# Block inversion of a gated linear recurrence: the second product of every level also crosses the partition halves, and the first products share one pair of banks

## The chip, the cores and the metric

One core of one Trainium2 chip runs the whole program. The metric is the device time of one execution in microseconds (us). Engines are named as in the profile: PE is TensorE (PEld its weight loads), ACT is ScalarE, DVE is VectorE, POOL is GpSimd, SP is SyncE, which issues most of the DMAs.

## The reference, cut to what matters

The model is one sequence of 256 tokens with 1024 features in float32 through a first block (a spatial gating mixer, an MLP, an RWKV-7 mixer, an MLP) and a second one (attention and pooling, then a mixture of experts). The change lies in the RWKV-7 mixer, whose recurrence over the tokens is

```python
def step(S, inp):
    r_t, w_t, k_t, v_t, kk_t, kka_t = inp
    sa = jnp.einsum('bhvk,bhk->bhv', S, -kk_t)
    S = (S * w_t[:, :, None, :] + sa[..., None] * kka_t[:, :, None, :]
         + v_t[..., None] * k_t[:, :, None, :])
    y = jnp.einsum('bhvk,bhk->bhv', S, r_t)
    return S, y
```

with 16 heads of 64 features.

## The kernel before: a chunked recurrence with a levelled inversion

The kernel is written engine by engine, each with its own instruction list, and semaphores between them. The recurrence is computed in 4 chunks of 64 tokens. Within a chunk each token's correction depends on the earlier ones, which is a unit triangular system of 64 x 64 for each head and chunk: 16 heads x 4 chunks. Two chunks share the 128 partitions: the lower half (partitions 0 to 63) holds the even chunk, the upper half the odd one. A pair of chunks is a tile t, 0 or 1.

The systems are inverted by blocks that double. `r_Y` holds the inverse (transposed) and begins with the inverses of the 2 x 2 diagonal blocks. Level lv, from 1 to 5, joins blocks of 2^lv to blocks of twice the size:

- the first product, `q_part`, line 2515, is Q = (the part of the matrix that this level joins, `r_level`) times (the odd blocks of Y), into PSUM;
- ScalarE copies it to `r_Q` (`product_q`, lines 969 to 971);
- the second product, `y_part` on TensorE, line 2527, is X times Q, where X is Y transposed;
- VectorE adds it to the odd blocks of Y (`y_part` on VectorE, line 1606), and in levels 1 to 4 transposes the new Y to X in blocks (line 1540). In level 1 it also reduces a piece of the values (`beside`, line 1596).

The work of a level is cut into 4 units: unit i is tile i // 2 and the eight heads of parity i % 2. A product of a unit is 16 matmuls of 64 x 64 weights by 32 columns, one for each head and half; in float32 each shows as two records in the trace, so a product is 32 records. The first product already sends head n // 2 = 0, 2, 4, 6 of the unit from each half to the same half, and heads 1, 3, 5, 7 from each half to the other one, into another bank, so that its matmuls go round all four combinations of half read and half written; ScalarE's copies at 970 and 971 bring the crossed ones back. The second product goes from each half to the same half only.

PSUM has 8 banks. The first product uses banks i % 2 and 4 + i % 2, the second bank 2 + i % 2, and banks 6 and 7 take turns for other work. That other work stands between the products, one piece `other(i)` behind each unit, with its copy on ScalarE: transposes of two inputs in levels 1 and 2 (line 2440, copies at 980 and 985), gate features in level 3 (line 2454, copy at 990), transposes for the bonus in level 4 (line 2468, copies at 997, two for a piece), and a masked product with the values in level 5 (line 2481, copy at 1002). The order in which TensorE issues all this is written out by hand at lines 2532 to 2543, ScalarE's at 1007 to 1014. GpSimd meanwhile makes the masks of the levels and of three matrices (lines 640 and 674). Behind level 5 the scan starts with line 2567, which waits for the inverse, for the last copy of the other work (`turned`) and for GpSimd's masks.

Of the kernel before, what the change touches and what calls it, by code (L numbers as in the profile page):

```python
# [23 lines left out]
ALU = mybir.AluOpType  # L24
# [3 lines left out]
P = 128  # L28
# [7 lines left out]
CH = 64  # L36
# [129 lines left out]
def build(nc, a, out):  # L166

    with ExitStack() as ctx:
        sems = {}

        def sem(name):
            if name not in sems:
                sems[name] = ctx.enter_context(nc.semaphore(name))
            return sems[name]
# [97 lines left out]
        r_M, r_Y, r_Aak, r_Ark, r_Arb = heads(1), heads(2), heads(3), heads(4), heads(6)  # L272
# [412 lines left out]
        def _(act):  # L685
# [176 lines left out]
            def rwkv():  # L862
# [101 lines left out]
                def product_q(lv, i):  # L964

                    act.wait_ge(sem("invQ_mm"), 4 * (lv - 1) + i + 1)
                    src, other_half = (ps[:, bank, 0:8 * CH // 2].rearrange("p (h s) -> p h s", h=8)
                                       for bank in (i % 2, 4 + i % 2))
                    act.activation(r_Q[:, i, 0::2, :], src[:, 0::2, :], ACT.Copy)
                    act.activation(r_Q[0:CH, i, 1::2, :], other_half[CH:2 * CH, 1::2, :], ACT.Copy)  # L970
                    act.activation(r_Q[CH:2 * CH, i, 1::2, :], other_half[0:CH, 1::2, :], ACT.Copy).then_inc(sem("invQ"), 1)
# [32 lines left out]
                for q in range(4):  # L1004
                    turned_bt(q)
                for lv, other in ((1, turned_kt), (2, turned_at), (3, gate), (4, bonus_part), (5, turned_U)):
                    product_q(lv, 0)
                    product_q(lv, 1)
                    other(0)
                    product_q(lv, 2)  # L1010
                    other(1)
                    product_q(lv, 3)
                    other(2)
                    other(3)

                for b in range(8):
                    t, q = b // 4, b % 4
# [180 lines left out]
        def _(dve):  # L1198
# [224 lines left out]
            def rwkv():  # L1423
# [102 lines left out]
                def blocks(ap, lv, odd):  # L1526

                    return ap.rearrange("p h (b two s) -> p h b two s", two=2, s=2 ** lv)[:, :, :, odd, :]
# [47 lines left out]
                def packed(bank, lv):  # L1576

                    return ps[:, bank, 0:8 * CH // 2].rearrange("p (h b s) -> p h b s", h=8, s=2 ** lv)
# [21 lines left out]
                for lv in range(1, 6):  # L1600
                    def y_part(i):
                        t, g = i // 2, i % 2
                        dve.wait_ge(sem("invY_mm"), 4 * (lv - 1) + i + 1)
                        for rows in ((slice(0, P),) if lv < 5 else (slice(0, CH // 2), slice(CH, 3 * CH // 2))):
                            y = blocks(r_Y[rows, t, g::2, :], lv, 1)
                            ins = dve.tensor_tensor(y, packed(2 + g, lv)[rows], y, ALU.add)
                        ins.then_inc(sem("invY"), 1)
                        if lv < 5:
                            dve.wait_ge(sem("invY"), 4 * (lv - 1) + i + 1)
                            transposed_blocks(i)  # L1610
                    for i in range(4):
                        y_part(i)
                        beside(lv, i)
# [469 lines left out]
        def _(pe):  # L2083
# [242 lines left out]
            def rwkv():  # L2326
# [174 lines left out]
                def blocks(ap, lv, odd):  # L2501

                    return ap.rearrange("p (b two s) -> p b two s", two=2, s=2 ** lv)[:, :, odd, :]
                pe.wait_ge(sem("mat_done"), 10)
                for lv in range(1, 6):
                    def q_part(i):
                        if lv > 1:
                            pe.wait_ge(sem("invY"), 4 * (lv - 2) + i + 1)
                        else:
                            pe.wait_ge(sem("mat_done"), i // 2 * 4 + 4)  # L2510
                        if lv < 5:
                            pe.wait_ge(sem("level_masked"), 2 * (lv - 1) + i // 2 + 3)
                        for n, (h, rows, at) in enumerate(unit_blocks(i)):
                            to = slice(CH, 2 * CH) if (n + n // 2) % 2 else slice(0, CH)
                            ins = pe.matmul(ps[to, i % 2 if n // 2 % 2 == 0 else 4 + i % 2, at], r_level[lv][rows, i // 2, h, :],  # L2515
                                            blocks(r_Y[rows, i // 2, h, :], lv, 1), start=True, stop=True)
                        ins.then_inc(sem("invQ_mm"), 1)

                    def y_part(i):
                        pe.wait_ge(sem("invQ"), 4 * (lv - 1) + i + 1)  # L2520
                        pe.wait_ge(sem("invX"), 4 * (lv - 1) + i + 1)
                        if lv > 1 or i >= 2:
                            pe.wait_ge(sem("invY"), 4 * (lv - 1) + i - 1)
                        else:
                            pe.wait_ge(sem("mat_done"), 12)
                        for n, (h, rows, at) in enumerate(unit_blocks(i)):
                            ins = pe.matmul(ps[rows, 2 + i % 2, at], r_X[rows, i // 2, h, :],  # L2527
                                            r_Q[rows, i, n // 2, :], start=True, stop=True)
                        ins.then_inc(sem("invY_mm"), 1)
                    other = (None, lambda q: token_major(r_kt, q), lambda q: token_major(r_at, q), gate_features,  # L2530
                             bonus_features, masked_values)[lv]
                    q_part(0)
                    q_part(1)
                    other(0)
                    y_part(0)
                    q_part(2)
                    y_part(1)
                    other(1)
                    q_part(3)
                    y_part(2)  # L2540
                    other(2)
                    y_part(3)
                    other(3)

                def chunk(c):

# [6 lines left out]
                for b in range(8):  # L2553
                    t, q = b // 4, b % 4
                    if q == 0:
                        pe.wait_ge(sem("invY"), 18 + 2 * t)
                        pe.wait_ge(sem("turned"), 24)
                        pe.wait_ge(sem("mat_masked"), 3)
                    for i in range(4):
                        h = 4 * q + i  # L2560
                        for c in (2 * t, 2 * t + 1):
                            _, rows, _ = chunk(c)
                            if c == 0:
                                o, right = ps[rows, (b + 4) % 8, P * i + CH:P * (i + 1)], r_AU[rows, t, h, 1, :]
                            else:
                                o, right = ps[rows, (b + 4) % 8, P * i:P * (i + 1)], r_AU[rows, t, h, :, :]
                            ins = pe.matmul(o, r_Y[rows, t, h, :], right, start=True, stop=True)  # L2567
                    ins.then_inc(sem("PS_mm"), 1)
# [473 lines left out]
```

## Time and profile before

| | us |
|---|---|
| median of 3 runs | 1090.72 (1090.68 to 1092.61) |
| the profiled execution | 1090.02 |
| its span in the trace | 1088.2 |
| PE busy | 1021.2, 94% of the span |
| ACT busy | 479.3, 44% |
| DVE busy | 469.6, 43% |
| POOL busy | 413.9, 38% |

The time of the profiled execution holds its span and 1.8 us around it. The five levels lie between 455.44 and 502.02 us from the start of the span, that is, in slices 17 to 19 of the 40 in which the page shows the busy tenths. Busy shares are of the whole span; the rows further down are cut to the levels. A start in the timeline is the start of the first instruction of a merged group, and its length reaches to the end of the last. The ends of matmuls are modelled: products that follow each other overlap in the timeline, and the chain of waits, which counts each microsecond once, shows what one adds.

### The profile page before, as it was taken

The page shows a single profiled execution, that of the slowest core. Times are in us where ns is not written, and L with a number is a line of the kernel's source. Part 1 is how long each engine was busy: PE and PEld are TensorE (multiplying, and loading weights), DVE is VectorE, ACT ScalarE, POOL GpSimd, SP SyncE. Part 2 cuts the span into 40 slices and gives each one's busy share as a digit, 9 for nine tenths or more (in the row PEclk, how much of TensorE's full clock was granted, in tenths as well). Part 3 has the DMA queues.
Part 4 walks back from the last instruction along what each step waited for, and adds up shares of the span by engine and source line. Part 5 has one row for each costly group of instructions (what it writes and reads, how often), then busy time and mean ns, then how long its engine had stood idle before and what let it go on. Part 6 is the DMA issues. An engine that isn't in the chain of part 4 may idle for free.

```text
span 1088.2 us, 21087 instructions
## 1 busy us (share of the span) xinstructions
PE 1021.2 (94%) x9117; PEld 848.6 (78%) x9130; DVE 469.6 (43%) x710; ACT 479.3 (44%) x722; POOL 413.9 (38%) x331
## 2 busy tenths in 40 slices
PE   8999999999999999999899999999999999966665
PEld 6799889998998998789789999998878755533332
DVE  4042431111115679652567877877533452111103
ACT  6445344556457676565155444343654321210012
POOL 1889876889995232691100000000665100000000
PEclk9999999999999999999999999999999999988889
DMA  9855556555553444000279897978546989999995
GB/s 352 287 165 192 193 166 183 192 175 192 193 193 117 131 177 146 3 4 4 79 270 325 313 343 277 329 259 283 204 156 226 419 316 420 420 421 420 421 419 213
DMA packets 104867, 261.16 MB, mean 240 GB/s; under 512 B 6432, under 2 KB 61088, under 8 KB 91472
## 3 DMA queue, kind: packets, MB, share of 16 engines
q1 hardware_dynamic: 99424, 249.78, 62.4%
q10 hardware_dynamic: 5360, 10.17, 2.8%
q8 instruction: 65, 1.06, 0.4%
q14 instruction: 18, 0.15, 0.0%
HBM read 258.88 MB, written 1.05 MB: 239 GB/s over the span
## 4 chain that ended last, share of the span: by engine, by line
PE 76%; DMA 12%; DVE 5%; issue 2%; ACT 2%; SPq 2%; POOL 1%; ACTq 0%; DVEq 0%; POOLq 0%
PE ps L2086 19%; PE ps L2088 18%; PE ps L2087 18%; DMA ring<-in_w_expert_down 9%; DMA arena<-in_w_expert_down 2%; PE ps L2949 2%; PE ps L2527 2%; SPq L586 1%; POOL wlo L612 1%; PE ps L2853 1%; PE ps L2515 1%; PE ps L2880 1%; PE ps L2307 1%; PE ps L2891 1%; PE ps L2567 1%
## 5 line engine op out<-in xcount | busy, mean ns | idle before, releaser
L612 POOL TENSOR_TENSOR wlo<-raw,whi 128x512 fp32r<-128x512 f32 x288 | 368.3, 1321 | 406.5 <-DVE diag L1222 243.1
L2086 PE MATMUL ps<-Hh,whi 128*128 128x256 f32 x832 | 237.2, 285 | 1.6 <-DVE Hl L1745 1.6
L2087 PE MATMUL ps<-Hl,whi 128*128 128x256 f32 x832 | 235.4, 283 | 0.0
L2088 PE MATMUL ps<-Hh,wlo 128*128 128x256 f32 x832 | 235.4, 283 | 0.0
L699 ACT ACTIVATE whi<-raw 128x2048 fp32r<-128x2048 f32 x114 | 215.5, 1909 | 25.5 <-PE ps L2088 20.4
L2086 PEld LDWEIGHTS ps<-Hh,whi 128*128 128x128 f32 x832 | 159.7, 192 | 1.5 <-issue 1.0
L2087 PEld LDWEIGHTS ps<-Hl,whi 128*128 128x128 f32 x832 | 159.6, 192 | 0.9 <-issue 0.2
L2088 PEld LDWEIGHTS ps<-Hh,wlo 128*128 128x128 f32 x832 | 159.6, 192 | 0.0
L2086 PE MATMUL ps<-whi,Fh 128*128 128x512 f32 x256 | 100.2, 391 | 0.0
L2087 PE MATMUL ps<-wlo,Fh 128*128 128x512 f32 x256 | 99.8, 390 | 0.0
L2088 PE MATMUL ps<-whi,Fl 128*128 128x512 f32 x256 | 99.7, 389 | 0.0
L1353 DVE TENSOR_TENSOR ps<-ps,arena 128x512 f32<-128x512 f32 x32 | 22.3, 697 | 172.3 <-ACT arena L828 172.3
L828 ACT ACTIVATE arena<-ps 128x512 f32<-128x512 f32 x32 | 19.1, 597 | 164.0 <-PE ps L2088 164.0
L1368 DVE TENSOR_TENSOR wlo<-raw,whi 128x2048 fp32r<-128x2048 f32 x31 | 70.8, 2285 | 9.1 <-ACT whi L699 9.1
L2880 PE MATMUL ps<-ring,arena 128*32 128x256 f32 x544 | 58.0, 418 | 7.1 <-DMA ring<-in_w_expert_gate 6.2
L2880 PE MATMUL ps<-arena 128*32 128x256 f32 x288 | 50.0, 412 | 10.3 <-DMA ring<-in_w_expert_gate 9.6
L2088 PEld LDWEIGHTS ps<-whi,Fl 128*128 128x128 f32 x256 | 48.1, 188 | 10.2
L2086 PEld LDWEIGHTS ps<-whi,Fh 128*128 128x128 f32 x256 | 48.2, 188 | 9.5
L2087 PEld LDWEIGHTS ps<-wlo,Fh 128*128 128x128 f32 x256 | 48.1, 188 | 9.3
L1161 ACT ACTIVATE arena<-ps 128x256 f32<-128x256 f32 x8 | 3.1, 384 | 114.3 <-PE ps L2880 114.3
L2086 PE MATMUL ps<-whi,Hh 128*128 128x512 f32 x128 | 51.3, 400 | 2.2 <-DVE wlo L1268 0.9
L2088 PE MATMUL ps<-whi,Hl 128*128 128x512 f32 x128 | 49.9, 390 | 0.0
(420 smaller groups left out, 1748.4 us busy)
## 6 DMA issues: line engine op xcount, KB each, us to landing
raw<-in_ffn_w SPq DMA_DIRECT2D x64, 1024.0 KB, 5.2
arena<-in_w_ada SPq DMA_DIRECT2D x24, 1024.0 KB, 7.0
ring<-in_w_expert_up SPq DMA_DIRECT2D x19, 1024.0 KB, 26.3
ring<-in_w_expert_gate SPq DMA_DIRECT2D x18, 1024.0 KB, 21.9
ring<-in_w_expert_down SPq DMA_DIRECT2D x17, 1024.0 KB, 25.8
raw<-in_sgu_w_in SPq DMA_DIRECT2D x16, 1024.0 KB, 7.8
raw<-in_rwkv_w_rkv SPq DMA_DIRECT2D x12, 1024.0 KB, 5.0
arena<-in_w_expert_up SPq DMA_DIRECT2D x11, 1024.0 KB, 25.5
```

Source lines behind the costliest of these rows:

```text
L586: sp.dma_start(expert_place(STEPS - 1, 2, b).rearrange("p (k n) -> p k n", k=2)[:, :, at], rows[:, :, at]).then_inc(sem("w_in_half" if hal ...
L612: ins = pool.tensor_tensor(wlo[n % RING][:, at], raw[n % RING][:, at], whi[n % RING][:, at].bitcast(F32), ALU.subtract)
L699: act.activation(whi[n % RING][:, :], raw[n % RING][:, :], ACT.Copy).then_inc(hi_done, 1)
L828: act.activation(r, ps[:, 4 + j, :], ACT.Relu).then_inc(sem("ffn_relu"), 1)
L1353: dve.tensor_tensor(hidden, hidden, r, ALU.mult).then_inc(sem("ffn_sq"), 1)
L1368: dve.tensor_tensor(wlo[n % RING][:, :], raw[n % RING][:, :], whi[n % RING][:, :].bitcast(F32), ALU.subtract).then_inc(lo_vector, 1)
L2086: pe.matmul(o, sh, mh, start=start, stop=False, skip_group_check=True)
L2087: pe.matmul(o, sh, ml, start=False, stop=False, skip_group_check=True)
L2088: return pe.matmul(o, sl, mh, start=False, stop=stop, skip_group_check=True)
L2527: ins = pe.matmul(ps[rows, 2 + i % 2, at], r_X[rows, i // 2, h, :], r_Q[rows, i, n // 2, :], start=True, stop=True)
L2880: ins = pe.matmul(ps[CAP * b:CAP * (b + 1), 6 + j, 0:DE], picked[step % 2][:, k, CAP * b:CAP * (b + 1)], w[:, k, :], start=k == 0, stop=k ...
L2949: ins = pe.matmul(ps[CAP * b:CAP * (b + 1), 4 + half, :], e_hidT[:, k, CAP * b:CAP * (b + 1)], w[:, k, 512 * half:512 * (half + 1)], start ...
```

## The change

The second product now sends its matmuls as the first does: heads 0, 2, 4, 6 of the unit to the same half, into bank 2 + i % 2, heads 1, 3, 5, 7 to the other half, into bank 4 + i % 2. VectorE's add of a unit becomes three in levels 1 to 4: one over all partitions for the straight heads, and for the crossed ones two over 64 partitions, each reading the other half of PSUM; in level 5, where only half the rows are needed, two become four. Banks 4 and 5 are taken from the first product, which uses banks 0 and 1 in every unit and so waits until ScalarE has copied the unit before. The order on TensorE and ScalarE is a plain round of units, and the scan's products wait for the whole inverse at once.

```diff
 # ScalarE
                     src, other_half = (ps[:, bank, 0:8 * CH // 2].rearrange("p (h s) -> p h s", h=8)
-                                       for bank in (i % 2, 4 + i % 2))
+                                       for bank in (0, 1))
...
                 for lv, other in ((1, turned_kt), (2, turned_at), (3, gate), (4, bonus_part), (5, turned_U)):
-                    product_q(lv, 0)
-                    product_q(lv, 1)
-                    other(0)
-                    product_q(lv, 2)
-                    other(1)
-                    product_q(lv, 3)
-                    other(2)
-                    other(3)
+                    for i in range(4):
+                        product_q(lv, i)
+                        other(i)
 # VectorE
                         dve.wait_ge(sem("invY_mm"), 4 * (lv - 1) + i + 1)
-                        for rows in ((slice(0, P),) if lv < 5 else (slice(0, CH // 2), slice(CH, 3 * CH // 2))):
-                            y = blocks(r_Y[rows, t, g::2, :], lv, 1)
-                            ins = dve.tensor_tensor(y, packed(2 + g, lv)[rows], y, ALU.add)
+                        low_half, high_half = ((slice(0, CH), slice(CH, 2 * CH)) if lv < 5 else
+                                               (slice(0, CH // 2), slice(CH, 3 * CH // 2)))
+                        for rows in ((slice(0, P),) if lv < 5 else (low_half, high_half)):
+                            y = blocks(r_Y[rows, t, g::4, :], lv, 1)
+                            dve.tensor_tensor(y, packed(2 + g, lv)[rows, 0::2], y, ALU.add)
+                        for rows, other in ((low_half, high_half), (high_half, low_half)):
+                            y = blocks(r_Y[rows, t, g + 2::4, :], lv, 1)
+                            ins = dve.tensor_tensor(y, packed(4 + g, lv)[other, 1::2], y, ALU.add)
                         ins.then_inc(sem("invY"), 1)
 # TensorE
+                        if lv > 1 or i > 0:
+                            pe.wait_ge(sem("invQ"), 4 * (lv - 1) + i)
...
-                            ins = pe.matmul(ps[to, i % 2 if n // 2 % 2 == 0 else 4 + i % 2, at], r_level[lv][rows, i // 2, h, :],
+                            ins = pe.matmul(ps[to, n // 2 % 2, at], r_level[lv][rows, i // 2, h, :],
...
                         for n, (h, rows, at) in enumerate(unit_blocks(i)):
-                            ins = pe.matmul(ps[rows, 2 + i % 2, at], r_X[rows, i // 2, h, :],
+                            to = slice(CH, 2 * CH) if (n + n // 2) % 2 else slice(0, CH)
+                            ins = pe.matmul(ps[to, 2 + i % 2 + 2 * (n // 2 % 2), at], r_X[rows, i // 2, h, :],
                                             r_Q[rows, i, n // 2, :], start=True, stop=True)
...
                     q_part(0)
-                    q_part(1)
-                    other(0)
-                    y_part(0)
-                    q_part(2)
-                    y_part(1)
-                    other(1)
-                    q_part(3)
-                    y_part(2)
-                    other(2)
-                    y_part(3)
-                    other(3)
+                    for i in range(4):
+                        other(i)
+                        if i < 3:
+                            q_part(i + 1)
+                        y_part(i)
...
-                        pe.wait_ge(sem("invY"), 18 + 2 * t)
+                        pe.wait_ge(sem("invY"), 20)
```

TensorE in level 1, before (2515 is the first product, 2527 the second, 2440 the other work; here each matmul counts once):

```order
L2515 MATMUL ps<-arena,wkv_80 64x32 x32
L2440 MATMUL ps<-cst,arena 128x128 x4
L2527 MATMUL ps<-wkv_84,wkv_85 64x32 x16
L2515 MATMUL ps<-arena,wkv_80 64x32 x16
L2527 MATMUL ps<-wkv_84,wkv_85 64x32 x16
L2440 MATMUL ps<-cst,arena 128x128 x4
```

and now (2517 is the first product, 2530 the second):

```order
L2517 MATMUL ps<-arena,wkv_80 64x32 x16
L2440 MATMUL ps<-cst,arena 128x128 x4
L2517 MATMUL ps<-arena,wkv_80 64x32 x16
L2530 MATMUL ps<-wkv_84,wkv_85 64x32 x16
L2440 MATMUL ps<-cst,arena 128x128 x4
L2517 MATMUL ps<-arena,wkv_80 64x32 x16
L2530 MATMUL ps<-wkv_84,wkv_85 64x32 x16
```

A level used to open with the first products of two units; now it opens with one, the other work follows, and then every unit is first product, second product, other work.

VectorE in level 1, one unit before:

```order
L1606 TENSOR_TENSOR arena<-ps,arena 128x8x16x2 [waits invY_mm]
L1540 STREAM_TRANSPOSE wkv_85<-arena 128x8x64 [waits invY]
L1596 TENSOR_REDUCE small<-arena 128x8
L1606 TENSOR_TENSOR arena<-ps,arena 128x8x16x2 [waits invY_mm]
L1540 STREAM_TRANSPOSE wkv_85<-arena 128x8x64 [waits invY]
```

and now:

```order
L1603 TENSOR_TENSOR arena<-ps,arena 128x4x16x2 [waits invY_mm]
L1606 TENSOR_TENSOR arena<-ps,arena 64x4x16x2 x2
L1535 STREAM_TRANSPOSE wkv_85<-arena 128x8x64 [waits invY]
L1591 TENSOR_REDUCE small<-arena 128x8
L1603 TENSOR_TENSOR arena<-ps,arena 128x4x16x2 [waits invY_mm]
```

One add became three, each of half the columns, and the transpose waits for the last of them.

TensorE at the end of level 5, before (2481 is the other work, 2567 the scan's first product):

```order
L2527 MATMUL ps<-wkv_84,wkv_85 64x32 [waits invY,invX,invQ]
L2527 MATMUL ps<-wkv_84,wkv_85 64x32 x15
L2481 MATMUL ps<-arena 64x64 [waits turned]
L2481 MATMUL ps<-arena 64x64 x15
L2567 MATMUL ps<-wkvAU,arena 64x64 [waits mat_masked,turned,invY]
```

and now:

```order
L2481 MATMUL ps<-arena 64x64 [waits turned]
L2481 MATMUL ps<-arena 64x64 x15
L2530 MATMUL ps<-wkv_84,wkv_85 64x32 [waits invY,invX,invQ]
L2530 MATMUL ps<-wkv_84,wkv_85 64x32 x15
L2564 MATMUL ps<-wkvAU,arena 64x64 [waits mat_masked,turned,invY]
```

The last second product now stands behind the last other work, next to the scan that needs it.

## Rows read from the trace of the kernel before

**Rows 1.** Busy time by stretch: levels 1 to 5 (stretch, length, engines' busy, clock)

```profile
455.44:463.87 8.43, 8.43 (x274) 7.60 (x273) 6.30 (x13) 5.78 (x17) 8.43 (x9) 1.00 0.02 5
463.87:472.30 8.43, 8.43 (x274) 7.59 (x273) 5.12 (x10) 5.67 (x16) 8.25 (x9) 1.00 0.01 4
472.30:482.63 10.33, 10.33 (x274) 8.63 (x273) 5.02 (x9) 5.67 (x16) 10.33 (x10) 1.00 0.01 3
482.63:491.06 8.43, 8.43 (x274) 7.60 (x273) 4.07 (x9) 6.29 (x19) 7.31 (x6) 1.00 0.02 4
491.06:502.02 10.96, 9.96 (x385) 9.69 (x385) 4.04 (x9) 6.29 (x18) 0.00 (x0) 1.00 0.02 5
```

**Rows 2.** Chain of waits, pieces of levels 1 and 5 (start, us, what)

```profile
448.85 2.02 PE ps L2422 x64
...
460.19 0.60 PE ps L2515 x32
460.79 0.92 PE ps L2527 x32
...
492.19 0.95 PE ps L2481 x32
```

**Rows 3.** Timeline, end of level 1 into level 2, and one copy of level 4

```profile
462.23 1.12 PE L2527 MATMUL ps<-wkv,wkv 64*64 64x32 f32 x32
...
463.28 0.66 PE L2440 MATMUL ps<-cst,arena 128*128 128x128 f32 x4
...
463.87 1.14 PE L2515 MATMUL ps<-arena,wkv 64*64 64x32 f32 x64
463.97 0.60 ACT L980 ACTIVATE arena<-ps 128x512 f32<-128x512 f32 x1 [1.04 <-PE ps L2440]
...
464.60 0.28 ACT L969 ACTIVATE wkv<-ps 128x128 f32<-128x128 f32 x1
...
464.93 0.66 PE L2440 MATMUL ps<-cst,arena 128*128 128x128 f32 x4
...
465.52 1.06 PE L2527 MATMUL ps<-wkv,wkv 64*64 64x32 f32 x30
...
485.10 0.84 ACT L997 ACTIVATE wkv<-ps,col 128x256 f32<-128x256 f32 x2
```

**Rows 4.** Groups of VectorE's instructions by shape (busy, mean ns)

```profile
L1606 DVE TENSOR_TENSOR arena<-ps,arena 128x256 f32<-128x256 f32 x16 | 6.8, 423 | 14.6 <-PE ps L2527 14.5
...
L1858 DVE TENSOR_TENSOR arena<-arena 128x128 f32<-128x128 f32 x2 | 0.6, 293 | 0.1
```

**Rows 5.** Timeline of VectorE: a unit of level 1, two adds of the scan

```profile
461.76 0.42 DVE L1606 TENSOR_TENSOR arena<-ps,arena 128x256 f32<-128x256 f32 x1
...
462.86 0.64 DVE L1596 TENSOR_REDUCE small<-arena 128x8 f32<-128x512 f32 x1
...
463.42 0.41 DVE L1606 TENSOR_TENSOR arena<-ps,arena 128x256 f32<-128x256 f32 x1
...
517.19 0.43 DVE L1629 TENSOR_TENSOR arena<-ps,arena 128x256 f32<-128x256 f32 x1 [2.54 <-PE ps L2604]
...
517.53 0.41 DVE L1630 TENSOR_TENSOR arena<-ps,cst 128x256 f32<-128x256 f32 x1
```

**Rows 6.** Timeline: GpSimd's last masks, and the end of level 5

```profile
481.26 8.68 POOL L674 TENSOR_TENSOR arena<-arena,cst 128x512 f32<-128x512 f32 x7
...
500.06 0.25 PE L2481 MATMUL ps<-arena 64*64 64x64 f32 x1
...
500.37 0.85 DVE L1606 TENSOR_TENSOR arena<-ps,arena 32x256 f32<-32x256 f32 x2 [1.14 <-PE ps L2527]
501.33 0.60 ACT L1002 ACTIVATE wkvAU<-ps 128x512 f32<-128x512 f32 x1 [1.27 <-PE ps L2481]
501.99 6.99 PEld L2567 LDWEIGHTS ps<-wkvAU,arena 64*64 64x64 f32 x128 [0.84 <-DVE arena L1606]
```

**Rows 7.** Busy time by stretch: one in which the clock fell

```profile
860.00:880.00 20.00, 18.76 (x126) 12.62 (x127) 14.75 (x61) 8.56 (x22) 0.00 (x0) 0.91 0.78 320
```

**Rows 8.** Waits of SyncE's DMA queue (us in total, times, longest)

```profile
SPq L569 <- PE ps L2880: 24.1, 11, 9.2
```

## The prediction

> **What bounds the kernel now.** I read the page first: one execution spans 1088.2 us (the table of times), and TensorE works through nearly all of it. The change touches one stretch, the five levels of the inversion, so next comes the table by level: the levels last 8.43, 8.43, 10.33, 8.43 and 10.96 us, 46.6 us in all, TensorE is busy all the time in the first four, and its granted clock is 1.00, the level of 2.4 GHz [rows 1]. In the chain of waits every piece of levels 1 to 4 is TensorE's. A unit's first product (32 records, L2515) takes 0.60 us there right behind other work, its second product (32 records of the same 64x32 form, L2527) 0.92 us [rows 2]. In the timeline the second product standing alone takes 1.05 us up to the next other work, that work 0.59, and the two first products at a level's start 1.06 [rows 3]. So a product in the stream costs 0.47 (first) or 0.93 (second), and each change between 64-row products and 128-row work some 0.13. A unit is 0.47 + 0.93 + 0.13 + 0.59 = 2.12 us, four of them 8.5: the level. Level 3 is 1.90 longer, so its other work takes 0.475 more, 1.06; level 5's takes 0.95 without a switch, as it is 64-row work [rows 2]. Whatever shortens the second product shortens the level, as long as the copies of ScalarE and the adds of VectorE keep up.
>
> **The faster second product.** The first product sends its 16 matmuls round all four combinations of input half and output half, the second only to two (half to its own half). The change gives the second the first's pattern, of the same shapes, so I take 0.47 instead of 0.93: 0.46 off each of 20 units, 9.2 us if nothing else waits. An earlier product of this kernel that uses all four combinations, L2422, has 64 records of 128 columns in 2.02 us, 31.6 ns each [rows 2]: four times the columns at the second product's price, which speaks for combinations, not operands, as what sets it.
>
> **The shared pair of banks.** The first product of unit i+1 now waits until ScalarE has copied unit i. From the start of a first product to its first copy it is 464.60 - 463.87 = 0.73 us, from there through three copies to the next product 465.52 - 464.60 = 0.92 [rows 3]: a first product can start 1.65 us behind the one before. (That copy also had to wait for ScalarE, free at 463.97 + 0.60; without that it would be 0.47 and the 0.25 between a product's last issue and its reader, below, so the same.) Inside a level TensorE has 0.47 + 0.47 + 0.13 + 0.59 = 1.66 to do meanwhile, so nothing shows. At a level's start there is no second product between first products 0 and 1: work of 0.47 + 0.13 + 0.59 = 1.19 against 1.65, so 0.46 us idle in levels 1, 2 and 4, none in level 3, 0.23 in level 5. Behind a first product ScalarE also copies the other work: 0.69 us after it starts [rows 3] and 0.63 long, so it is done at 1.07 + 0.69 + 0.63 = 2.39, just when the next first product (1.66 + 0.73) is there. In level 4 the copy is 0.84 long [rows 3], 0.24 more over two units of waiting, 0.1 a unit, 0.3 us in the level. Queued behind a waiting first product are the second product and everything later on TensorE, so these waits count in full.
>
> **VectorE's adds.** One add of 256 columns (423 ns [rows 4]) becomes one of 128 columns on all partitions and two on 64, which read the other half. No row has an add that reads another half than it writes. The nearest is 128 columns, 293 ns [rows 4]. Adds on the same partitions overlap: L1630 starts 0.34 after L1629, which is 0.43 long [rows 5]; the two adds of level 5, which start at partitions 0 and 64, do not: 0.85 for two [rows 6]. The three start at different partitions, so I take 0.30 each, 0.90 in all, 0.48 more than before. The bounds are 0.21 (as if they overlapped) and 0.43 (as if half the columns saved nothing). The Trainium skill, VectorE: DVE Perf Modes, section Two Vector instructions with no wait between them, says that an instruction whose input or output starts in another quadrant than the last one's is held until the earlier ones are finished; the level 5 pair agrees. Without that rule the sum would take the 0.21, and come out 0.5 us lower.
> A unit of VectorE in level 1 is now 463.42 - 461.76 = 1.66 us, of which the reduce's 0.56 is missing in later levels [rows 5]; it becomes 2.14 and 1.58. TensorE brings units every 1.65, so VectorE falls behind by 0.5 a unit in level 1, 1.9 us at its end. The add of a unit starts 463.42 - 462.23 = 1.19 behind the start of its second product [rows 3, 5], 0.25 behind the end of its issue. The second product of unit i+2 needs unit i's adds (bank and sum): of two units (3.3) 0.47 + 0.25 + 0.95 are used, 1.6 is slack. So the last second product of level 2 slips by 0.2, and then VectorE holds its place. POOL's masks, wanted behind level 5, end at 481.26 + 8.68 = 489.94 [rows 6]; the new end is 495.1, so they stay hidden.
>
> **The end.** Before, the last other work starts at 500.06, its copy at 501.33, and the scan's products at 501.99 [rows 6]: 1.93 us. Now a second product is last: 0.47, then 0.25 to VectorE's start, four adds 1.20, and 0.06, as from the copy's end to TensorE: 1.98.
>
> **The sum,** each from first product 0 to the next level's. Level 1: 1.65 + 3 x 1.66 + 0.47 = 7.10, saves 1.33. Level 2: the same + 0.2 = 7.30, saves 1.13. Level 3: 1.66 + 3 x 2.13 + 0.47 = 8.52, saves 1.81. Level 4: 7.41, saves 1.02. Level 5: 1.65 + 3 x 1.89 + 1.98 = 9.30 of 10.96, saves 1.66. Together 6.9 us, not 9.2. What follows waits for this end through TensorE, ScalarE and VectorE; SyncE's expert loads wait for TensorE as well [rows 8], so they move along. The profiled execution took 1090.02 us, 0.7 under the median of 1090.72; it would take 1083.1, and the median **1083.8 us**. A measurement of this kernel tells some 0.2% (2.2 us) from no change.
>
> **Rivals.**
> A, the forecast: 1083.8, own range 1082.0 to 1085.3 (adds of 0.21 to 0.36). Chance 0.70.
> B, VectorE paces the levels: each add costs 0.43. A unit is 2.53 in level 1 and 1.97 later, so the first two levels take its pace, 18.0 us instead of 14.4, and the end takes 0.5 more; level 3 catches up 0.8. It saves 3.6: 1087.1. For it: the 32-partition adds of level 5 cost as much as those of 128, so something fixed is in them. Against: the 293 ns row. The Trainium skill, TensorEngine Tiling (Array Packing), section PSUM Bottleneck, warns that the copying out of PSUM may bound once tiling has sped TensorE up; this rival and the 0.46 waits are how it would look here. 0.15.
> C, the second product is no faster. Then a level is 1.65 + 3 x 2.12 + 0.93 = 8.94, 0.5 over today's in levels 1, 2, 4, nothing in 3, 0.2 in 5: 1.7 us slower, 1092.4, still within 0.2%. The Trainium skill, TensorE: Matmul & The Clock Gate, section Packing small matmuls, says that a weight load overlaps a running matmul only where the row group differs; both products already alternate the row half at each matmul, so by that rule alone crossing brings nothing. Against: 0.47 and 0.93 for equal row orders [rows 2]. 0.05.
> D, slower: an add that reads the other half costs more than about 0.62 us. Levels 1 to 4 hold 32 such adds; VectorE's other work there is 4 x 1.54 + 12 x 0.98 = 17.9 us. At 0.55 each it equals the 35.6 us of now; above 0.62 the kernel is over 2.2 us slower; at 0.70 some 5, 1096. For it: no row excludes it. Against: ScalarE's two crossing copies fit with the straight one into 0.92 us [rows 3]. 0.05.
> E, given back: 1090.7, as the expert loads or a lower clock take the gain. For it: the granted clock is 0.91 in a stretch with TensorE busy 18.76 of 20 us [rows 7]. Against: it was 1.00 beside 1.0 us of idling in level 5 [rows 1], and what is new is some 1.5 us at the end and 0.46 at three places. 0.05.
>
> **The numbers.** Faster by over 0.2% are A and B, 0.85; the same C and E, 0.10; slower D, 0.05. The range takes in A and B, 0.85: 1082.0 to 1087.4.
>
> **What would show it.** Second product in the chain 0.47 per 32 records; a wait of about 0.46 for ScalarE's L971 before the second first product of levels 1, 2 and 4; VectorE's three adds of about 0.29 back to back and 2.14 us a unit in level 1; levels of 7.1, 7.3, 8.5, 7.4 and 9.3 us; all that follows 6.9 us earlier. A second product of 0.9 would make it wrong, as would TensorE waiting for VectorE in more than one place, or a lower clock.

## The result, and the profile after

The changed kernel takes 1088.17 us (median of 20 runs, 1086.91 to 1092.37), the kernel before beside it 1090.51 (20 runs, 1089.56 to 1092.84). The ratio is 0.9981, with a 95% interval of 0.9973 to 0.9988: 2.1 us faster, where 6.9 were forecast. The profiled execution took 1088.97 us, its span 1087.1, which is 1.1 less than before. The levels, cut from first product 0 to first product 0 as in [rows 1]:

```profile
455.44:462.81 7.37, 6.85 (x270) 5.90 (x269) 5.26 (x13) 6.37 (x18) 7.37 (x8) 1.00 0.02 6
462.81:471.89 9.08, 7.36 (x291) 6.35 (x284) 8.15 (x22) 5.68 (x17) 8.90 (x9) 0.96 0.02 5
471.89:481.63 9.74, 9.74 (x284) 7.74 (x281) 6.40 (x17) 5.43 (x16) 9.74 (x10) 0.86 0.02 4
481.63:489.38 7.75, 6.97 (x288) 5.95 (x281) 5.86 (x16) 6.25 (x20) 7.75 (x7) 1.00 0.02 4
489.38:501.14 11.76, 8.30 (x400) 7.82 (x392) 6.71 (x21) 5.94 (x18) 0.60 (x1) 1.00 0.01 4
```

They are 45.7 us together instead of 46.6. Levels 1 and 4 came down by 1.06 and 0.68. Level 3 came down by 0.59, with some of it at a lower clock. Levels 2 and 5 are longer than before, by 0.65 and 0.80, although TensorE is busy only 8.30 us of the last, against 9.96 before. In levels 2 and 3 the granted clock is below 1. The chain of waits (start, us, what) says what lies between the pieces:

```profile
457.12 0.67 PE ps L2517 x32
457.79 0.47 PE ps L2530 x32
458.25 0.59 PE ps L2440 x4
...
468.60 0.36 PE ps L2530 x25
468.96 1.31 issue
470.27 0.32 PE ps L2530 x7
...
471.17 1.01 PE ps L2530 x32
472.18 0.85 PE ps L2517 x32
473.03 1.83 PE ps L2454 x4
...
490.05 0.36 PE ps L2481 x10
490.41 0.55 issue
...
493.77 0.68 issue
...
496.97 0.93 issue
497.89 0.56 PE ps L2530 x25
...
500.21 0.29 DVE arena L1603
500.51 0.28 DVE arena L1606
500.81 0.29 DVE arena L1606
501.15 1.85 PE ps L2564 x25
```

The second product (now L2530) takes 0.47 us for its 32 records, just as forecast, against 0.92 in [rows 2]. But TensorE stops in the middle of products, once after 25 of 32 records for 1.31 us, and "issue" says that it waits for no semaphore there. These pauses are 0.10, 1.31, 0.32, 0.55, 0.68 and 0.93: 3.9 us. The pieces of [rows 2] have none of them; the whole chain of before has one in the middle of a product, 0.27 in level 5. And from 471.2 to 474.8 every piece is longer (1.01 for 0.60, 0.85 for 0.47, 1.83 for 1.06): 1.6 us by these three. The table of stretches of 1 us shows why, the clock being the third number from the end:

```profile
470.00:471.00 1.00, 0.73 (x11) 0.62 (x11) 0.37 (x3) 0.00 (x0) 0.90 (x2) 1.00 0.00 0
471.00:472.00 1.00, 1.00 (x38) 0.91 (x37) 0.95 (x3) 0.60 (x1) 0.92 (x2) 0.57 0.06 16
472.00:473.00 1.00, 1.00 (x41) 0.94 (x37) 0.97 (x4) 0.00 (x0) 1.00 (x2) 0.50 0.00 0
...
475.00:476.00 1.00, 1.00 (x65) 0.96 (x58) 0.01 (x1) 0.96 (x3) 1.00 (x2) 1.00 0.00 0
```

The clock went from 2.4 to 1.2 GHz for some 3.5 us, right behind the pause of 1.31. VectorE is as forecast: this is its timeline in level 1, to be held against [rows 5].

```profile
458.38 0.29 DVE L1603 TENSOR_TENSOR arena<-ps,arena 128x128 f32<-128x128 f32 x1 [1.99 <-PE ps L2530]
458.69 0.59 DVE L1606 TENSOR_TENSOR arena<-ps,arena 64x128 f32<-64x128 f32 x2
459.31 0.71 DVE L1535 STREAM_TRANSPOSE wkv<-arena 128x512 f32<-128x512 f32 x1
...
460.51 0.28 DVE L1603 TENSOR_TENSOR arena<-ps,arena 128x128 f32<-128x128 f32 x1
```

Three adds of 0.28 to 0.30 back to back, a unit every 460.51 - 458.38 = 2.13 us. So neither the product nor the adds took the gain. What did is in the DMA part of the page. For the stretch from 489 to 500 us it has one queue:

```profile
q8 instruction: 3, 0.05, 1.5%
```

The profile calls what queue 8 moves instructions: 0.05 MB in three packets, 16 KB each. Its packets and the pauses in the after trace, with the number of TensorE's first record behind the pause (matmuls, weight loads and semaphore instructions counted from the program's start):

```
block fetched (us)    pause of TensorE     record   mod 256
460.18 to 461.13      462.43 to 462.53     6833     177
467.95 to 468.83      468.96 to 470.27     7345     177
485.18 to 486.14      487.18 to 487.50     8369     177
488.72 to 489.68      490.41 to 490.96     8625     177
492.20 to 493.14      493.77 to 494.45     8881     177
495.62 to 496.49      496.97 to 497.89     9137     177
```

All six stand at the same place modulo 256, whatever instruction is there: a second product, other work, a first product. TensorE goes on 1.3 to 1.4 us after the block's data are in, and the fetch of the next block starts 1.0 to 1.2 us after that (behind the border in level 2 that TensorE passes at 465.99 without a pause, 2.0, which is why the block for 468.96 is late). I call this theory S, the supply: a block of 256 instructions is fetched only when TensorE passes into the one before it, so the shortest round is about 1.2 + 0.95 + 1.35 = 3.5 us for 256 instructions, 13.5 ns each. A unit of levels 1 to 4 is 64 + 64 + 8 = 136 records (a float32 matmul is two loads and two matmuls), one of level 5 is 192. At the unit times of the prediction a block lasted 256/136 x 2.12 = 4.0 us before, over 3.5, and 256/136 x 1.66 = 3.1 after, under it. In level 5 it was 256/192 x 2.35 = 3.1 before, which is where the one pause of 0.27 stood, and 2.5 after.

### The profile page after: what moved, and what is told of

Read it like the earlier page. It is cut to its first block, busy times and chain, and to the rows that moved or that the text cites. A ratio compares the mean times of both kernels' runs of the same rounds, so it can differ in the third digit from the quotient of the medians.

```text
span 1087.1 us, 21144 instructions
## 1 busy us (share of the span) xinstructions
PE 1017.5 (94%) x9130; PEld 842.0 (77%) x9130; DVE 477.5 (44%) x750; ACT 479.2 (44%) x722; POOL 413.8 (38%) x331
## 3 DMA queue, kind: packets, MB, share of 16 engines
q8 instruction: 65, 1.06, 0.4%
## 4 chain that ended last, share of the span: by engine, by line
PE 76%; DMA 11%; DVE 5%; issue 2%; ACT 2%; SPq 2%; POOL 1%; ACTq 0%; DVEq 0%; POOLq 0%
PE ps L2086 19%; PE ps L2088 18%; PE ps L2087 18%; DMA ring<-in_w_expert_down 9%; DMA arena<-in_w_expert_down 2%; PE ps L2946 2%; SPq L586 1%; POOL wlo L612 1%; PE ps L2517 1%; PE ps L2850 1%; PE ps L2530 1%; PE ps L2877 1%; PE ps L2307 1%; PE ps L2888 1%; PE ps L2170 1%
## 5 line engine op out<-in xcount | busy, mean ns | idle before, releaser
L2877 PE MATMUL ps<-arena 128*32 128x256 f32 x288 | 50.2, 419 | 10.2 <-DMA ring<-in_w_expert_gate 9.7
L2088 PEld LDWEIGHTS ps<-whi,Fl 128*128 128x128 f32 x256 | 48.1, 188 | 10.2
```

Source lines behind the costliest of these rows:

```text
L2088: return pe.matmul(o, sl, mh, start=False, stop=stop, skip_group_check=True)
L2877: ins = pe.matmul(ps[CAP * b:CAP * (b + 1), 6 + j, 0:DE], picked[step % 2][:, k, CAP * b:CAP * (b + 1)], w[:, k, :], start=k == 0, stop=k ...
```

## The experiments

The rivals to S: **B**, VectorE or ScalarE paces the levels (the prediction's own); **P**, products that cross into four quadrants hold each other up in PSUM; and the lower clock as the whole loss.

**The second product straight again.** Banks of the first product and the order of work stay as changed.

```diff
-                            ins = pe.matmul(ps[to, 2 + i % 2 + 2 * (n // 2 % 2), at], r_X[rows, i // 2, h, :],
+                            ins = pe.matmul(ps[rows, 2 + i % 2, at], r_X[rows, i // 2, h, :],
 # VectorE: back to one add (two in level 5)
```

> The changed kernel with its second product put back in the straight form (both halves stay, whole adds on VectorE); first products, their shared banks and the order of the work stay as changed. Theory S (TensorE is starved of instructions: it gets a block of 256 about every 3.45 us, 13.5 ns each, so a unit of 136 instructions cannot go below 1.83 us): the second product takes 0.93 again, a unit of levels 1, 2 and 4 has 2.1 us of work and hides the fetches, so no stall of over 0.2 us stands in levels 1 to 4, the granted clock stays at full speed, and the levels come to 8.9, 8.9, 10.6, 8.9 and 11.3 (the shared banks leave a gap of about 0.46 at each level's start). Rival B (VectorE or ScalarE paces the levels): with one add per unit instead of three the units are shorter than in the changed kernel, levels of about 7.5 and 9.5. Rival P (products that cross halves into four quadrants hold each other up in PSUM): the stalls go too, but in proportion to the products, and level 5 comes back to 10.96 or less.

Levels of 8.84, 8.93, 10.35, 8.93 and 11.44 us, clock 1.00, 1093.36 us in all, ratio 1.0017 (1.0005 to 1.0029):

```profile
456.09:464.93 8.84, 8.42 (x271) 7.54 (x270) 5.63 (x11) 6.38 (x18) 8.36 (x9) 1.00 0.02 5
```

No pause in levels 1 to 4, and one in level 5, of 0.41 us, at record 9137, the place of the last one in the changed kernel. The levels are not the 7.5 and 9.5 us that B expected. The run by itself does not refute B, as the product grew by 0.46 too. B falls by the chain of the changed kernel above, in which neither VectorE nor ScalarE has a piece before the end of level 5. P is left, as the crossing of the second product went with the pauses. The run also prices the shared banks by themselves: 0.4 to 0.5 us in levels 1, 2 and 4 and none in 3, as the prediction had worked out. Level 5 is 0.48 longer too, where 0.2 was forecast, but the pause of 0.41 is in it. This kernel is close to the prediction's rival C, 1.7 us slower, and came out 1.9 slower by the ratio.

**Satisfied waits ahead of each product,** in the changed kernel and in the one before, one execution each.

```diff
+                        for _ in range(8):
+                            pe.wait_ge(sem("mat_done"), 10)
                         for n, (h, rows, at) in enumerate(unit_blocks(i)):
```

> The changed kernel with 8 waits that are long satisfied ahead of each first and each second product (16 more instructions per unit, 320 in all, no more matmuls). Theory S: 16 x 13.5 ns = 0.22 us per unit where TensorE lives from one block of instructions to the next: levels 1, 2 and 4 grow by 0.7 to 0.9 us each, level 5 by 0.8 to 0.9, level 3 (152 instructions, 2.05 us against 2.12 of work) by at most 0.4; about 3 us in all, and the number of fetched blocks goes up by one. Rival (the stalls have to do with the products, VectorE or PSUM): a satisfied wait costs its own 10 to 20 ns at most wherever it stands, and then as much in the kernel before as here; or nothing in either.

> The kernel before with the same 8 satisfied waits ahead of each first and each second product (16 more instructions per unit). Theory S: a unit of levels 1 to 4 has 2.12 us of TensorE work and 152 instructions are fetched in 2.05, so levels 1 to 4 grow by at most 0.3 us each; level 5 (208 instructions, 2.81 us to fetch against 2.35 of work) grows by 0.8. Rival: the same cost per unit in all levels and the same as in the changed kernel with these waits.

Both expectations missed. The changed kernel came to 1097.05 us, the one before to 1103.11; levels 8.1, 9.9, 10.5, 10.8 and 12.9 (a stretch of lower clock in levels 4 and 5 among it), and 9.4, 9.4, 11.1, 9.3 and 12.0. The eight waits became four records, not eight, and took 0.13 to 0.20 us a product in TensorE's own stream, in the kernel before as well (levels 0.7 to 1.1 longer). So a satisfied wait is not a cheap filler, and the pair tells nothing of S by its times. It does by its places: with more records ahead, the pause at record 7345 no longer stood in level 2's second product but after 29 records of a first product of level 2, and five others again at 177 modulo 256. The borders had moved against the products, and the pauses with the borders.

**Longer work with few instructions.**

```diff
                     def product(bank):
+                        pe.matmul(bank, zeros, zero_cols, start=True, stop=True)
 # in gate_features (level 3) and masked_values (level 5)
```

> The changed kernel with one more matmul of zeros (bf16, 128x128 by 128x512, two instructions) ahead of each piece of other work in levels 3 and 5, into the bank that the piece then overwrites. Theory S: its 0.25 to 0.4 us are TensorE work with hardly an instruction, so level 5, which waits for instructions, hides them (grows by 0 to 0.4 us in all), and level 3, where work and fetch are near each other, grows by 0.6 to 1.4. Rival (TensorE's own pace, or VectorE behind it, sets the levels): both levels grow alike, by 1.0 to 1.6. Also looked at: whether the lower granted clock at the start of level 3 comes back.

One execution: level 3 took 9.26 us, level 5 12.66. In the chain the extra matmul and the gate work take 0.32 + 0.86 instead of 1.06, so the added work is only 0.12 a unit in level 3; beside the 8.79 of the repetition below that is just its 0.47, less than the 0.6 that was the least expected. In level 5 the piece grew from 0.96 to 1.40, 1.8 us in all, the level by 0.35 to 0.9 against three traces of the changed kernel, and its pauses (0.45, 0.16 and 0.53) fell from between 2.2 and 2.7 us to 1.1. So half or more of the added work went into the pauses, less than S expected, and neither theory's growth was met. The lower clock did not come back.

**Half the instructions, the same columns.** This was to decide between S and P: the second product as 16 bf16 matmuls of zeros with twice the columns, which cross as before. The inverse is not computed.

```diff
-                            ins = pe.matmul(ps[to, 2 + i % 2 + 2 * (n // 2 % 2), at], r_X[rows, i // 2, h, :],
-                                            r_Q[rows, i, n // 2, :], start=True, stop=True)
+                            wide = slice(at.start, at.start + CH)
+                            ins = pe.matmul(ps[to, 2 + i % 2 + 2 * (n // 2 % 2), wide], zeros[rows, 0:CH],
+                                            zero_cols[rows, 0:CH], start=True, stop=True)
```

> The changed kernel with each fp32 matmul of the second product (64x32, two weight loads and two matmuls) replaced by one bf16 matmul of zeros with 64 columns (one load, one matmul) into the same banks, halves and places, overlapping its neighbour: 32 instead of 64 instructions a product, the same columns to stream. Its result (zeros) is added, so the inverse is not computed; all waits, adds and copies stay. Theory S (instruction supply, 13.5 ns each): a unit has 104 instructions, 1.40 us to fetch against about 1.66 of work, so levels 1 to 4 have no stall without a wait and come to about 7.0 to 7.4 (1, 2, 4) and 8.3 to 8.8 (3), level 5 (160 instructions, 2.16 us) to 9.5 to 10.2. Theory P (the crossing writes themselves hold TensorE up): stalls as in the changed kernel, levels 7.4, 8.1 to 9.1, 9.7, 7.7, 11.8.

```profile
455.17:461.98 6.81, 5.56 (x209) 4.53 (x209) 5.00 (x12) 5.98 (x18) 6.81 (x7) 1.00 0.01 4
...
484.22:495.19 10.97, 7.38 (x337) 6.74 (x330) 6.72 (x22) 6.25 (x18) 5.45 (x5) 1.00 0.01 3
```

The levels took 6.81, 7.19, 8.25, 6.80 and 10.97. Levels 1, 2 and 4 have no pause of this kind; TensorE waits for ScalarE's copies there, 0.26 a unit. The product took only 0.14 to 0.16 us in the stream, so these levels are also shorter by TensorE's work, and are no clean measure of the supply. Against P stands that all writes cross and levels 1, 2 and 4 run through. But two things missed. Level 3 had a pause of 0.86 (record 7342), and level 5, with pauses of 0.42, 0.72 and 1.14, took 10.97 instead of 9.5 to 10.2. There the next fetch started 1.30, 1.71 and 2.18 us behind the passing of a block, and ahead of level 3's pause 2.24: so 3.5 us is the shortest round between two pauses, not a fixed one, and what delays a fetch further these runs don't say. This run alone does not settle it, then. What speaks against P without the crossing is below: in the kernel in which level 5's second product is straight, that level still pauses at the same records.

**The scan's start.** Four of the scan's products change banks, so that the first two need only the first tile.

```diff
-                    if q == 0:
-                        pe.wait_ge(sem("invY"), 20)
+                    bank = (b + 2) % 4 + 4 if b < 4 else b - 4
+                    if b == 0:
+                        pe.wait_ge(sem("invY"), 18)
...
+                    if b == 2:
+                        pe.wait_ge(sem("invY"), 20)
```

> The changed kernel with the first four products of the scan turned by two banks (6, 7, 4, 5 instead of 4, 5, 6, 7), so that the first two need only the inverse of the first token tile (18 adds done, not 20) and start right behind the last product of level 5. Theory S: the 1.31 us that TensorE waits for VectorE ahead of the scan go, but a stretch of level 5 that starves gives the time back as a later wait for a block: 0.5 to 1.3 us less from the start of the levels to the end of the scan's first eight products. Rival (the scan's first product waits for ScalarE's last copies of the other work instead): no gain.

The end of the chain from the last pause on:

```profile
495.81 0.92 issue
496.74 0.56 PE ps L2530 x25
497.29 0.89 PE ps L2481 x30
...
498.24 0.44 PE ps L2530 x28
498.68 0.30 issue
498.98 7.09 PE ps L2567 x111
```

Level 5 is 10.73 us, 1.0 to 1.6 under the three traces of the changed kernel; the wait of 1.31 became 0.30, and the scan's eight products took 7.5 us as there. S's direction and size held in this trace; in the timed repetition below level 5 took 11.29, which is 0.5 to 1.0 under.

**The same with level 5's second product and adds straight,** timed.

```diff
+                            if lv == 5:
+                                to = rows
+ # and the whole adds on VectorE for lv == 5, level 5 in bank 2 + i % 2 alone
```

> As the kernel with the early scan, and level 5's second product and adds in the straight form (levels 1 to 4 stay crossed). Theory S: level 5 lives from block to block anyhow, so its second product may take 0.93 for nothing and VectorE's adds are 0.86 instead of four of 0.29 (1.16): level 5 comes to 11.0 to 11.6 instead of 11.8. With the early scan 1087.0 to 1088.0 in all, ratio to before 0.9965 to 0.998, so 0 to 1.5 us under the changed kernel. Rival (TensorE's own pace rules level 5): level 5 grows by 4 x 0.46 = 1.8.

1087.60 us, ratio 0.9981 (0.9972 to 0.9990). Level 5 took 11.35 us, within S's 11.0 to 11.6. But the crossed product with the same early scan took 10.73 and 11.29 in its two traces, so straight is no gain either, as S had hoped: of the 4 x 0.46 = 1.8 us of added work 0.1 to 0.6 shows. Its pauses of 0.55, 0.16 and 0.72, together 1.4, stand at the same places as those of the crossed product (0.55, 0.68 and 0.92 in the trace above), the one of 0.72 in the middle of a straight product: a straight second product pauses too once the level is short of instructions. The rest of the added work lies in these shorter pauses; the last unit, behind the last pause, cannot hide its own.

**The changed kernel twice more.**

> The changed kernel itself once more, for its trace and its time beside the others. Theory S: the waits for a block stand at the same records as in the first trace (level 2's second product after 25 of its 32 records, and every 256 records from there), whatever their length. If the lower granted clock is set off by the 1.31 us stall of level 2, it comes back when that stall is over 1 us long and not when it is shorter; levels 2 and 3 then take 1.5 to 2 us less and the whole 1086.9 to 1087.5.

```profile
462.82:471.30 8.48, 7.03 (x291) 6.02 (x284) 8.01 (x22) 5.63 (x17) 8.35 (x9) 1.00 0.02 6
471.30:480.09 8.79, 8.76 (x288) 6.95 (x281) 6.66 (x17) 5.69 (x17) 8.74 (x8) 1.00 0.02 5
...
487.59:499.64 12.05, 8.31 (x401) 7.83 (x393) 6.71 (x21) 5.96 (x18) 2.59 (x3) 1.00 0.02 4
```

1087.91 us, ratio 0.9985 (0.9975 to 0.9995). The levels are 7.20, 8.48, 8.79, 7.50 and 12.05, together 44.0 us, 2.5 less than before, at full clock throughout. The pauses stand at 7342, 8622, 8878 and 9134, 174 modulo 256 (this trace has three records fewer ahead of the levels), for 1.03, 0.55, 0.68 and 1.20 us. Level 2's pause was over 1 us and the clock did not fall, so my rule for it is refuted.

> The changed kernel once more on the same chip as the early scan, to compare the two and for a third trace: the lower granted clock behind level 2's stall was there in one of two traces. Theory S: waits for a block at the same records; 1087 to 1088.5, ratio 0.9975 to 0.9985; levels 1 to 5 sum to 44.0 without the lower clock and to 45.7 with it.

1088.23 us, ratio 0.9979 (0.9970 to 0.9988). In the profiled execution, 1091.68 us, level 2's pause was 1.31 again, and behind it:

```profile
468.71 1.31 issue
...
472.17 2.00 PE ps L2454 x4
```

```profile
471.31:484.42 13.11, 13.11 (x288) 10.00 (x280) 6.64 (x17) 5.66 (x17) 13.11 (x12) 0.61 0.01 3
```

Level 3 took 13.11 instead of 8.79, and the levels 48.9 instead of the 45.7 that I had expected with the lower clock: more than in the kernel before. The clock fell in both traces of the changed kernel in which that pause was 1.31; it did not in one with 1.03, nor in the three with the early scan (0.63, 1.03 and 0.91), nor with longer work (0.63). But pauses of 1.20 in level 5 of both repetitions and one of 1.14 there in the half-instruction kernel were followed by full clock, and one of 1.04 in the kernel with satisfied waits by a fall. What decides is open.

**A row of small matmuls** ahead of level 1, to measure the supply by itself.

```diff
+                for _ in range(768):
+                    pe.matmul(ps[0:32, 0, 0:8], zeros[0:32, 0:32], zero_cols[0:32, 0:8], start=True, stop=True)
```

> The changed kernel with a row of 768 very small bf16 matmuls of zeros (32x32 weights, 8 columns; a load and a matmul each, 1536 instructions, six blocks of 256) ahead of level 1, with no wait and no reader: the supply of instructions measured by itself. Theory S: once the block ahead is used up, 256 instructions take 3.4 to 3.5 us, in steps: a burst of 256, then an idle stretch, each burst starting 1.3 to 1.5 us after a fetch's data end; the row takes 17 to 20 us. Rival (the pace of the small matmuls of the levels is TensorE's own): the row runs evenly, at 10 to 15 ns for a load and as much for a matmul, with no idle stretch of over 0.2 us.

```profile
455.28 13.52 PE ps L2507 x508
468.81 0.44 issue
469.25 3.57 PE ps L2507 x128
472.82 0.17 issue
472.99 3.73 PE ps L2507 x132
```

The row took 21.4 us at a granted clock of 0.50, where TensorE itself needs 3.4 to 3.6 us for 256 instructions. So it measures neither theory's pace. The pauses it has, 0.44 and 0.17, are 128 matmuls (256 records) apart and at 174 modulo 256.

**The early scan timed,** beside the last repetition.

> The kernel with the early scan, all levels as changed, timed. Its first trace had 10.7 us in level 5 where the changed kernel had 11.8 and 12.1, so theory S, with the scan's start as the only difference, expects 1.1 to 1.3 us under the changed kernel: ratio to the kernel before 0.996 to 0.998. Rival: the scan's later products give it back, and it stands at 0.998 to 0.9985 like the changed kernel.

1087.62 us, level 5 11.29, ratio 0.9977 (0.9968 to 0.9987), 0.6 us under the changed kernel beside it with intervals that overlap almost wholly; 1.1 to 1.3 were expected. Its levels are 43.4 us (44.0 and 48.9 in two traces of the changed kernel). Faster than the kernel before, then; that it beats the changed kernel is seen in the trace of the levels but not shown by the clock of whole runs.

**All traces together.** In the thirteen traces 59 pauses of TensorE of more than 0.1 us, from the start of the levels to the scan, begin at 174 or 177 modulo 256. In the middle of a product there is no other, but for two of 0.12 and 0.15 among the added satisfied waits. That the blocks' borders are what TensorE waits at is shown by this. That P is not what stops it follows from the same, from the straight products that stop at the same places (0.27 in the kernel before, 0.41 in the first experiment, 0.72 with level 5 straight), and from other work (L2481) and the row of small matmuls being cut there too.

## Why the prediction was wrong

It gave 1083.8 us and a range of 1082.0 to 1087.4; 1088.17 lies above it. By its steps, against the repetition at full clock:

- The second product at 0.47 us: right.
- The shared banks, 0.46 us at the starts of levels 1, 2 and 4: right (0.42 "issue" behind the first other work, and 0.4 to 0.5 a level in the kernel with the straight product).
- Three adds of 0.30: right, 0.28 to 0.30. Unit of VectorE in level 1: 2.13 for 2.14. Rival B and rival D fall with it, and rival C with the first point.
- The levels: 7.10, 7.30, 8.52, 7.41 and 9.30 forecast; 7.20, 8.48, 8.79, 7.50 and 12.05 measured. Levels 1, 3 and 4 are within 0.3. The 1.18 of level 2 are its pause of 1.03 and 0.15 more. The 2.75 of level 5 are three pauses, 2.43, and 0.3 more.

**The step that failed** is the first: "9.2 us if nothing else waits", and with it "whatever shortens the second product shortens the level, as long as the copies of ScalarE and the adds of VectorE keep up". A third supplier was left out, the one of the instructions. Unit times of 1.66 and 1.89 us with 136 and 192 instructions ask for a block every 3.1 and 2.5 us; the fetch gave one in 3.5 at best. Level 5 had nothing to gain: its 4 x 192 instructions are three blocks, 10.4 us at 13.5 ns each, and with the wait at its end it came to 11.8 to 12.3, over the 10.96 of before. For each of levels 1, 2 and 4 the same 13.5 ns give an estimate of 7.3 us (4 x 136 instructions), close to the forecast. So they could gain, and levels 1 and 4 did. Level 3 was never short, as its units of 2.13 us ask for a block every 4.0. In level 2 the pause of 1.03 is more than the shortest round explains: in both repetitions the fetch ahead of it started 1.4 us behind the border, and 1.96 in the first trace, where 1.0 to 1.25 are usual, and the round took 4.0 and 4.3 us. Why that fetch was late is open. The trace of before had the sign: the one pause in level 5, 0.27 at record 8878, 174 modulo 256, and the count of 192 records a unit. I read its idling as the level's end.

Rival E, the gain given back, came in part, in a form it named (a lower clock) but not where it put it: the clock fell in the levels, behind a pause. By the longer pieces it cost 1.6 us in one profiled execution, by level 3 (13.11 against 8.79) 4.3 in another, and nothing in a third. It may be part of what makes the changed kernel's runs spread (1086.91 to 1092.37), which is not shown: those of the kernel before spread too (1089.56 to 1092.84). Of the missing 4.8 us, 3.5 are pauses in the full-clock trace; how much of the rest is clock in the median run cannot be told from three traces.

The Trainium skill, Runtime: NRT & Kernel Launch, section Instruction fetch mechanics, describes blocks of 16 KiB, 256 instructions, of which the sequencer fetches the next while it executes the current one, and calls the cost of crossing a border mostly hidden. The traces agree on size and order (packets of 16 KB, pauses 256 records apart). On hiding they agree for the kernel before but for its 0.27, with 4.0 us a block in levels 1, 2 and 4; in the changed kernel up to 1.31 us a border were not hidden, and there the measurement decides.

## What to carry to other kernels

Before a product of small float32 matmuls is made faster, count TensorE's instructions in the stretch (four for each float32 matmul) and divide: here a block of 256 came every 3.5 us at best, so below 13.5 ns an instruction nothing was gained, and 1.8 us of work added in level 5 showed as 0.1 to 0.9. A pause named "issue" in the middle of a product, at the same record number modulo 256 each time, is that limit. Fewer and larger instructions took it away in three of five levels here; faster ones brought it on. A stretch that starves can also lose its clock: in one execution the levels took 48.9 us for the 46.6 of before.

## What was not expected of the hardware

- The round of instruction blocks: the fetch starts 1.0 to 1.3 us behind the passing of a border in most rounds in which TensorE starves (1.4 to 2.0 ahead of level 2's pause, up to 2.2 in the half-instruction kernel and 2.5 with satisfied waits), takes 0.9 to 1.5, and TensorE goes on 1.2 to 1.6 behind its end.
- Adds of 64 partitions that read the other half of PSUM cost 0.29 us, as the straight add of 128 partitions with as many columns (0.28).
- Satisfied semaphore waits in TensorE's stream cost 0.13 to 0.20 us for eight, which show as four records.
- The granted clock fell to 0.50 for 3.5 us in one execution and 10 us in another behind the same pause of 1.31 us, while TensorE was busy at every microsecond of the stretch.
